# Past states folded on GpSimd, the skip term on the kernel's diagonal, and a new order of inputs and weights

## The chip, the cores and the metric

One Trainium2 chip, eight cores. Each core runs the same program on its own 64 of the 512 tokens; it recomputes what it needs of the past, and no core waits for another. The time is device microseconds of the slowest core, as the median of several runs. TensorE multiplies (PE in the profile; PEld is its weight load), DVE is the vector engine, ACT the scalar engine, POOL is GpSimd, SP is the queue that issues the weight transfers.

## The reference

One layer of a residual block with D = 1024:

```
h = rmsnorm(x);  z = h @ W_in                 # split: u (512) | value v (512) | gate g (512)
y_ssm  = glu(gelu(S5(u)))                     # 32 groups x 16 channels, 64 complex states each, plus D*u
h      = v * sigmoid(g)
y_conv = silu(layernorm(causal_conv31(h)))    # depthwise, width 31
x = x + concat(y_ssm, y_conv) @ W_out
x = x + PEER(rmsnorm(x))                      # 8 heads, top 16 of 128^2 single-neuron experts
out = rmsnorm(x)
```

S5 is a diagonal complex recurrence: the state is multiplied by a power of lambda each frame and takes in B u; the output is the real part of C times the state, plus the skip term D u.

## The kernel before

**S5 in blocks of eight frames.** A core looks at a window of 512 frames, 64 blocks (NSUB) of SUB = 8. The last 8 blocks are its own, the 56 before them (PAST) are past. TensorE makes u, turns it (`sub_inputs`, L645) and multiplies it by a table, which gives each block's contribution z to the 64 complex states (`sub_states`, L658); z stays in PSUM banks 0 to 3, in two halves of 8 pairs of groups. DVE brings the 56 past blocks together (`past_state`, L976, one call for each half): four products with powers of lambda (L984 to L987), a sum over runs of 8 blocks (L989), a difference and a sum that make real and imaginary part of them, then the same with far powers (L995 to L999). `block_states` (L1001) turns the own blocks' z (L1008 to L1014) and scans over them, `own_states` (L1025) spreads the states over the 8 frames of a block, half by half.

**The output y** is built up in PSUM bank 6 by three kinds of product: the skip term (`skip_term`, L706: identity times D u, which also clears the bank), the own inputs through a Toeplitz kernel of eight lags (`own_block`, L712; the kernels come from `own_kernels`, L665, over ACT's copies at L474), and the states (`state_outputs`, L721). The own inputs reach channel-major form by 32 small transposes (`own_inputs`, L676) and ACT's copies (L478); ACT makes D u from them (L484). `y_done` releases the gelu.

**The conv branch.** `conv_product` (L686) makes g and v of the own frames and the halo. ACT takes the sigmoid, DVE multiplies v by it (h, L1044), TensorE turns h (L742, L743), ACT copies it (`hc`), and the 31 taps are products on DVE (channel tiles 2 and 0), ACT (tile 1, 31 instructions) and GpSimd (tile 3, L376), summed by DVE (`tap_sums`, L1054).

**Order.** Each engine's order is written out by hand. TensorE: own kernels, sub inputs, states of both halves, own inputs, the gate product, the value product, skip term, two lags (LAGS_FIRST), the transposes of h, six lags, state outputs of both halves, then the GLU gate and the projections by W_out. SP waits in this order: `sq_added` (first half of W_out), `u_done` (value weights), `z_done` (wq[0] in two parts), `g_done` (wq[3]), `ht_done` (second half of W_out), `v_done` (wq[1]), `cv_done` (wq[2]). These weights are 2 MB each. Behind the mixer come the queries, the routing on DVE, and 64 gathers each of expert rows by GpSimd from two tables (L389, L396).

Of the kernel before, what the change touches and what calls it, by code (L numbers as in the profile page):

```python
# [9 lines left out]

# [15 lines left out]
P = 128  # L26
# [59 lines left out]
REG_C = 21600  # L86
SUM_AT = 3
SUMS_AT = (3, 4, 5)
LAGS_FIRST = 2
# [28 lines left out]
def build(nc, vecs, ssm, wdiag_d, cblk_d, bt_d, xw_d, xc_d, xr_d, winu_d, winc_d, wout_d, wq_d, bd_d, keys_d, g2_d, gf_d, u_tab, v_tab,  # L118
          out_d):
    with ExitStack() as ctx:  # L120
# [47 lines left out]
        winc = reg_a[:, 8192:16384].rearrange("p (h k n) -> p h k n", h=2, k=NC)  # L168
# [7 lines left out]
        z_prod = reg_a[:, 6144:6144 + 4 * HALF * PAST].rearrange("p (i a c) -> p i a c", i=4, a=HALF)  # L176
        reg_b = sb("reg_b", [P, 8192])
        sq = reg_b[:, 0:4096].rearrange("p (k t) -> p k t", k=NC)
# [25 lines left out]
        def cut(n):  # L204
# [27 lines left out]
        uT, u_skip = (cut(CT * OWN).rearrange("p (a t) -> p a t", a=CT) for _ in range(2))  # L232
        s_run, s_far = (cut(4 * HALF * RUNS).rearrange("p (i a q) -> p i a q", i=4, a=HALF) for _ in range(2))
        s_red = cut(4 * HALF).rearrange("p (i a) -> p i a", i=4)
# [23 lines left out]
        cb_in, warm_zero, kernels_zero = sems("cb_in warm_zero kernels_zero")  # L258
        dt_done, exps_done, mag_done, angle_done, trig_done = sems("dt_done exps_done mag_done angle_done trig_done")
        abr_done, abi_done, ceff_done, mask_done = sems("abr_done abi_done ceff_done mask_done")  # L260
        u_done, u_out, nat_out, uto_done, uto_out, skip_done = sems(
            "u_done u_out nat_out uto_done uto_out skip_done")
# [38 lines left out]
        def _(sp):  # L301
# [9 lines left out]
            sp.dma_start(winc[:, 0], winc_d[:, 0]).then_inc(winc_in[0], 16)  # L311
# [37 lines left out]
        def _(pool):  # L349
# [22 lines left out]
            pool.memset(kernel_flat, 0.0).then_inc(kernels_zero, 1)  # L372

# [27 lines left out]
        def _(act):  # L401
# [73 lines left out]

            act.wait_ge(uto_done, 1)
            for j2 in range(2):
                act.activation(  # L478
                    uT.rearrange("p a (c j i) -> p j a c i", c=OWN_SUB, j=2)[:, j2],
                    PS[:, (4, 7)[j2], :].rearrange("p (i a c) -> p a c i", i=HALF_SUB, a=CT)[:, :, 32 - OWN_SUB:32],  # L480
                    ACT.Copy).then_inc(uto_out, 1)
            act.wait_ge(uto_out, 2)
            for a in range(CT):
                act.activation(u_skip[:, a], uT[:, a], ACT.Copy, scale=vec[:, V_D + a:V_D + a + 1]).then_inc(skip_done, 1)  # L484

            act.wait_ge(g_done, 1)
            for i, cols in enumerate((slice(0, H_OWN), slice(H_OWN, H_ALL))):
                act.activation(g_sig[:, cols], PS[:, 4, cols], ACT.Sigmoid, scale=rstd[:, T // P + i:T // P + i + 1]
                               ).then_inc(gs_done, 1)
# [6 lines left out]
            for a in CONV_ORDER:  # L496
                act.activation(cprod[a][:, :, WIDTH], vec[:, V_CB + a:V_CB + a + 1].broadcast_to([P, OWN]), ACT.Copy
                               ).then_inc(cbias_done, 1)
# [65 lines left out]
        def _(pe):  # L564
# [100 lines left out]
            def own_kernels():  # L665

                pe.wait_ge(ceff_done, 1)
                pe.wait_ge(m1_out, 7)
                for a in range(PAIRS):
                    for ri, ab in enumerate((ab_r, ab_i)):  # L670
                        mm = pe.matmul(PS[a % 4 * PW:(a % 4 + 1) * PW, 5, (a // 4) * P:(a // 4 + 1) * P],
                                       c_eff[:, ri, a, :], ab[:, a].rearrange("p j h -> p (j h)"), start=(ri == 0),
                                       stop=(ri == 1), skip_group_check=True)
                mm.then_inc(kt_done, 1)

            def own_inputs():  # L676

                for j in range(HALF_SUB):
                    for a in range(CT):
                        for j2 in range(2):  # L680
                            rows = slice(j2 * 64 + 32, j2 * 64 + 64)
                            mm = pe.transpose(PS[:, (4, 7)[j2], (j * CT + a) * 32:(j * CT + a + 1) * 32],
# [3 lines left out]
            def conv_product(half):  # L686

                pe.wait_ge(winc_in[half], 16)
                if half == 0:
                    pe.wait_ge(xcs_done, 1)  # L690
                    pe.wait_ge(uto_out, 2)
                else:
                    pe.wait_ge(kt_out, 2)
                bank = PS[:, 4 + half, :]
                flags = [dict(start=(k == 0), stop=(k == NC - 1), skip_group_check=True) for k in range(NC)]
                for k in range(NC):
                    for e in range(2):
                        mm = pe.matmul(bank[e * OWN:(e + 1) * OWN, 0:H_OWN], xc[:, k, HALO:XC],  # L698
                                       winc[:, half, k, e * H_OWN:(e + 1) * H_OWN], **flags[k])
                for k in range(NC):  # L700
                    for q in range(4):
                        mm = pe.matmul(bank[q * HALO:(q + 1) * HALO, H_OWN:H_ALL], xc[:, k, 0:HALO],  # L702
                                       winc[:, half, k, q * P:(q + 1) * P], **flags[k])
                mm.then_inc((g_done, v_done)[half], 1)

            def skip_term():  # L706

                pe.wait_ge(kernels_out, QUADS)
                pe.wait_ge(skip_done, CT)
                pe.matmul(PS[:, 6, 0:CT * OWN], ident[:], u_skip.rearrange("p a t -> p (a t)"), start=True, stop=False,  # L710
                          skip_group_check=True)
            def own_block(lags):  # L712

                for lag in lags:
# [6 lines left out]
            def state_outputs(half):  # L721

                pe.wait_ge(e_done, half + 1)
                for a in range(half * HALF, (half + 1) * HALF):
                    for i in range(4):
                        mm = pe.matmul(y_part(a), c_eff[:, i // 2, a, :], own_s[i][:, a, :], start=False,  # L726
                                       stop=(half == 1 and i == 3), skip_group_check=True)
# [16 lines left out]
            own_block(range(LAGS_FIRST, SUB))  # L744
# [125 lines left out]
        def _(dve):  # L870
# [105 lines left out]
            def past_state(half):  # L976
# [6 lines left out]
                            for x in (pr, pi))  # L983
                tt(v4(z_prod[:, 0]), v4(z_r), n_r, ALU.mult)  # L984
                tt(v4(z_prod[:, 1]), v4(z_i), n_i, ALU.mult)
                tt(v4(z_prod[:, 2]), v4(z_r), n_i, ALU.mult)
                tt(v4(z_prod[:, 3]), v4(z_i), n_r, ALU.mult).then_inc(z_read, 1)  # L987
                dve.wait_ge(z_read, half + 1)
                step(dve.tensor_reduce(s_run.rearrange("p i a q -> p (i a q)"),  # L989
                                       z_prod.rearrange("p i a (q r) -> p (i a q) r", r=RUN), AX_X, ALU.add))  # L990
                tt(s_run[:, 0], s_run[:, 0], s_run[:, 1], ALU.subtract)
                step(tt(s_run[:, 2], s_run[:, 2], s_run[:, 3], ALU.add))
                far_r, far_i = (x[:, mine, FAR] for x in (pr, pi))
                for i, (k, far) in enumerate(((0, far_r), (2, far_i), (0, far_i), (2, far_r))):
# [3 lines left out]
                tt(d_r[:, mine, 0], s_red[:, 0], s_red[:, 1], ALU.subtract)  # L998
                step(tt(d_i[:, mine, 0], s_red[:, 2], s_red[:, 3], ALU.add))  # L999

            def block_states():  # L1001
# [12 lines left out]
                step(tt(d_i[:, :, later], d_i[:, :, later], q_1[:, :, later], ALU.subtract))  # L1014
                flat = lambda x: x.rearrange("p a k -> p (a k)")
# [314 lines left out]
```

## Time and profile before

| | |
|---|---|
| median of 3 runs | 339.54 us (339.36 to 342.07) |
| profiled execution | 340.8 us, its span 339.0 us on the slowest core (core 2) |
| spans of the eight cores | 329.6 to 339.0 us |
| busy on core 2 | PE 225.1, DVE 196.8, POOL 157.2, ACT 76.7 us |
| moved by DMA | 91.3 MB, of it 67.1 MB the gathers |

The profile is of one execution. Its times count from the first instruction of the core's program. A timeline row gives start, duration and idle time ahead of it with what ended that; "issue" is idle time for which the profile shows no reason. The granted clock of TensorE is a share of full speed, 1.0 or 0.5.

### The profile page before, as it was taken

How to read it: one execution, taken by the hardware profiler on the slowest of the kernel's cores; microseconds unless marked ns; L12 is line 12 of the kernel's file. 1: busy time of each engine (PE TensorE's matmuls, PEld its weight loads, DVE VectorE, ACT ScalarE, POOL GpSimd, SP SyncE). 2: the span in 40 equal slices, each digit the busy share in tenths (PEclk: the TensorE clock that was granted, in tenths of full speed). 3: DMA queues.
4: the chain of work that ended last, by engine and by line, in shares of the span. 5: the costliest groups of instructions: out<-in, count | busy, mean ns of one | idle time of the engine just before them, and what ended most of it. 6: DMA issues, size and time to landing. Idle time of an engine off the chain costs nothing.

```text
span 339.0 us, 3715 instructions; the slowest of 8 cores (329.6 to 339.0 us)
## 1 busy us (share of the span) xinstructions
PE 225.1 (66%) x1369; PEld 94.2 (28%) x1369; DVE 196.8 (58%) x470; ACT 76.7 (23%) x162; POOL 157.2 (46%) x154
## 2 busy tenths in 40 slices
PE   0999996999987710246684655785566564665874
PEld 0344675789834300001140101141101010110111
DVE  0698822999821777995533795535696533445401
ACT  3591665319651120110010110010110000000101
POOL 7000000001300288788777758777647877763100
PEclk9999998997899965555587555578555555557597
DMA  7998433668563099999999999999999999999921
GB/s 148 315 342 255 161 104 148 247 251 263 236 247 95 0 268 312 321 330 324 335 307 334 332 334 327 340 343 338 307 333 326 337 333 319 330 335 330 349 83 33
DMA packets 23537, 91.31 MB, mean 269 GB/s; under 512 B 2656, under 2 KB 2912, under 8 KB 22368
## 3 DMA queue, kind: packets, MB, share of 16 engines
q0 software_dynamic: 18432, 67.12, 59.5%
q1 hardware_dynamic: 5008, 23.83, 21.0%
q8 instruction: 11, 0.18, 0.2%
q10 hardware_dynamic: 80, 0.13, 0.1%
q14 instruction: 6, 0.05, 0.0%
HBM read 90.81 MB, written 0.26 MB: 269 GB/s over the span
## 4 chain that ended last, share of the span: by engine, by line
DMA 32%; PE 30%; POOL 20%; issue 8%; DVE 7%; ACT 1%; SPq 0%; DVEq 0%; POOLq 0%; ACTq 0%
DMA reg_c<-v_tab_in,eid 19%; POOL reg_c L389 12%; DMA reg_c<-u_tab_in,eid 11%; PE PS L610 9%; POOL reg_c L396 8%; PE PS L860 3%; PE PS L716 2%; PE PS L698 2%; PE PS L768 2%; PE PS L726 2%; DMA reg_a<-winu_in 2%; PE PS L658 2%; PE PS L645 1%; PE PS L815 1%; PE PS L702 1%
## 5 line engine op out<-in xcount | busy, mean ns | idle before, releaser
L860 PE MATMUL PS<-reg_c,reg_b 128*64 128x512 f32 x256 | 110.7, 974 | 86.9 <-DMA reg_c<-v_tab_in,eid 86.8
L1194 DVE SCALAR_TENSOR_TENSOR reg_c<-reg_c,xn 128x1024 f32<-128x1024 f32 x64 | 77.7, 1225 | 74.9 <-DMA reg_c<-u_tab_in,eid 74.8
L389 POOL DMA_INDIRECT reg_c<-u_tab_in,eid x64 | 76.1, 1189 | 55.1 <-DVE eid L1127 36.5
L396 POOL DMA_INDIRECT reg_c<-v_tab_in,eid x64 | 70.8, 1106 | 27.1 <-issue 15.5
L860 PEld LDWEIGHTS PS<-reg_c,reg_b 128*64 128x64 f32 x256 | 19.0, 190 | 174.7 <-DMA reg_c<-v_tab_in,eid 112.9
L376 POOL TENSOR_TENSOR reg_a<-hc,vec 128x1984 f32<-128x1984 f32 x1 | 4.1, 4093 | 76.5 <-DVE reg_a L1050 76.5
L610 PE MATMUL PS<-reg_a 128*128 128x512 f32 x64 | 30.8, 631 | 8.1 <-DMA reg_a<-winu_in 8.1
L548 ACT ACTIVATE gact<-dots 128x4 f32<-128x4 f32 x16 | 3.3, 204 | 119.0 <-DVEq L1229 119.0
L610 PEld LDWEIGHTS PS<-reg_a 128*128 128x128 f32 x64 | 12.4, 203 | 22.8 <-issue 22.1
L815 PE MATMUL PS<-reg_a,x2T 128*64 128x256 f32 x96 | 14.3, 463 | 0.0
L533 ACT ACTIVATE q_sb<-PS,ss 128x256 f32<-128x256 f32 x4 | 1.9, 470 | 43.5 <-PE PS L815 43.5
L815 PEld LDWEIGHTS PS<-reg_a,x2T 128*64 128x64 f32 x96 | 8.5, 172 | 8.2 <-issue 6.1
L1241 DVE TENSOR_TENSOR reg_b<-PS,reg_b 128x512 f32<-128x512 f32 x1 | 0.7, 692 | 14.4 <-ACT reg_b L557 14.4
L1054 DVE TENSOR_REDUCE cv<-reg_a 128x64 f32<-128x2048 f32 x4 | 9.0, 2280 | 0.0
L716 PEld LDWEIGHTS PS<-reg_c 128*128 128x128 f32 x64 | 8.1, 208 | 0.1
L716 PE MATMUL PS<-reg_c 128*128 128x64 f32 (+7 forms) x64 | 8.1, 281 | 0.0
L658 PE MATMUL PS<-reg_a,reg_c 128*64 128x64 f32 x128 | 5.7, 269 | 3.2 <-issue 3.2
L698 PE MATMUL PS<-reg_a,reg_b 128*64 128x256 f32 x64 | 7.3, 382 | 0.6 <-ACT reg_c L478 0.6
L539 ACT ACTIVATE gates<-reg_b,gstat 128x16 f32<-128x16 f32 x4 | 1.2, 307 | 28.7 <-DVEq L1184 21.4
L501 ACT ACTIVATE reg_a<-hc,vec 128x64 f32<-128x64 f32 x31 | 7.6, 394 | 0.0
L1213 DVE TENSOR_TENSOR reg_b<-dup_eye,gates 128x256 f32<-128x256 f32 x16 | 6.8, 424 | 0.6
L409 ACT ACTIVATE reg_a<-reg_a,vec 128x512 f32<-128x512 f32 x8 | 5.7, 711 | 5.1 <-DMA reg_a<-xw_in 3.0
(263 smaller groups left out, 283.7 us busy)
## 6 DMA issues: line engine op xcount, KB each, us to landing
reg_a<-wq_in SPq DMA_DIRECT2D x3, 2048.0 KB, 8.7
reg_a<-winc_in SPq DMA_DIRECT2D x2, 2048.0 KB, 12.7
reg_b<-wout_in SPq DMA_DIRECT2D x2, 2048.0 KB, 9.4
reg_a<-xw_in SPq DMA_DIRECT2D x8, 256.0 KB, 6.2
reg_a<-winu_in SPq DMA_DIRECT2D x8, 256.0 KB, 7.3
reg_c<-wq_in SPq DMA_DIRECT2D x2, 1024.0 KB, 6.9
reg_c<-u_tab_in,eid POOLq DMA_INDIRECT x64, 20.6
reg_c<-v_tab_in,eid POOLq DMA_INDIRECT x64, 21.1
```

The lines of the kernel that those rows point to most:

```text
L389: pool.indirect_dma_start(uring[:, s, :], None, u_tab, bass.IndirectOffsetOnAxis(ap=eid[:, hp, k:k + 1], axis=0)).then_inc(u_full[s], 16)
L396: pool.indirect_dma_start(vring[:, s, :], None, v_tab, bass.IndirectOffsetOnAxis(ap=eid[:, hp, k:k + 1], axis=0)).then_inc(v_full[s], 16)
L501: ins = act.activation(cprod[1][:, :, k], hc[:, 1, C0 + k:C0 + k + OWN], ACT.Copy, scale=vec[:, V_CW + WIDTH + k:V_CW + WIDTH + k + 1])
L610: return pe.matmul(PS[:, j, :], xg[:, k, j * P:(j + 1) * P], winu[:, k, :], start=(k == 0), stop=(k == NC - 1))
L658: mm = pe.matmul(PS[rows, 2 * half + ri, (a % HALF) * NSUB:(a % HALF + 1) * NSUB], m1[:, ri, a, rows], u_sub[:, g, :], start=True, stop=True)
L698: mm = pe.matmul(bank[e * OWN:(e + 1) * OWN, 0:H_OWN], xc[:, k, HALO:XC], winc[:, half, k, e * H_OWN:(e + 1) * H_OWN], **flags[k])
L716: pe.matmul(PS[:, 6, a * OWN:(a + 1) * OWN].rearrange("p (c j) -> p c j", j=SUB)[:, :, lag:SUB], kernels[:, a * SUB + SUB - 1 - lag, :], u ...
L815: mm = pe.matmul(PS[e * OWN:(e + 1) * OWN, hp % 2, 0:2 * P], x2T[:, k, :], wq[hp][:, k, e * 2 * P:(e + 1) * 2 * P], start=(k == 0), stop=( ...
L860: mm = pe.matmul(PS[h * OWN:(h + 1) * OWN, 4, :], v_lhs[:, b % LHS_SLOTS, n % BATCH, :], vring[:, s, h * BANK:(h + 1) * BANK], start=False ...
L1054: dve.tensor_reduce(cv[:, a, :], cprod[a], AX_X, ALU.add).then_inc(cv_done, 1)
L1194: ins = stt(uring[:, s, :], uring[:, s, :], 1.0, xn[:], ALU.mult, ALU.mult, accum_out=dots[:, hp, k:k + 1])
L1213: tt(v_lhs[:, b % LHS_SLOTS], pair_eye[:].rearrange("p (o t) -> p o t", o=1).broadcast_to([P, BATCH, OWN]), gates[:, hp, part].rearrange(" ...
```

## The change

- SP sends the value weights at `sq_added`, into the place of the squares (`reg_b`), and W_out's first half after `v_done`; wq[1] goes with wq[0] at `z_done`, wq[3] behind W_out's second half at `ht_done`.
- `past_state` is split. DVE makes the four products of one half and then of the other (`past_products`); GpSimd makes the difference and the sum in place, before the sums over runs; DVE then sums two planes in place of four (`past_runs`), with the own blocks' products (`block_inputs`) between the two halves, and does the far powers for both halves at once (`past_states`).
- The skip term: GpSimd adds D to the diagonal of the lag-0 kernels. A product of zeros clears the y bank.
- TensorE: own inputs behind the conv products, then the transposes of h, then the whole own block. ACT's and DVE's orders follow: the sigmoid and three bias copies come ahead of the own inputs' copies; h stands between the own states of the two halves.
- The kernel products and the state products go round the four column groups, one product each.

The diff, cut to its core:

```diff
             sp.wait_ge(sq_added, 2)
-            sp.dma_start(wout[:, 0:CT, :], wout_d[:, 0:CT, :]).then_inc(wout_in[0], 16)
-            sp.wait_ge(u_done, 4)
-            sp.dma_start(winc[:, 1], winc_d[:, 1]).then_inc(winc_in[1], 16)
+            sp.dma_start(winc[1], winc_d[:, 1]).then_inc(winc_in[1], 16)
...
-            sp.wait_ge(g_done, 1)
-            sp.dma_start(wq[3], wq_d[3]).then_inc(wq_in[3], 16)
+            sp.dma_start(wq[1], wq_d[1]).then_inc(wq_in[1], 16)
+            sp.wait_ge(v_done, 1)
+            sp.dma_start(wout[:, 0:CT, :], wout_d[:, 0:CT, :]).then_inc(wout_in[0], 16)
             sp.wait_ge(ht_done, 1)
             sp.dma_start(wout[:, CT:NC, :], wout_d[:, CT:NC, :]).then_inc(wout_in[1], 16)
-            sp.wait_ge(v_done, 1)
-            sp.dma_start(wq[1], wq_d[1]).then_inc(wq_in[1], 16)
+            sp.dma_start(wq[3], wq_d[3]).then_inc(wq_in[3], 16)
...
+            skip_diag = xn[:, 0:CT * P].rearrange("p (a m) -> p a m", a=CT)
+            lag_0 = kernels.rearrange("p (a n) m -> p a n m", a=CT)[:, :, SUB - 1]
...
+            pool.wait_ge(pool_chain, 14)
+            pool.wait_ge(kernels_out, QUADS)
+            tt(lag_0, lag_0, skip_diag, ALU.add).then_inc(skip_done, 1)
+            for half in range(2):
+                pool.wait_ge(zp_done, 4 * half + 4)
+                tt(z_prod[half][:, 0], z_prod[half][:, 0], z_prod[half][:, 1], ALU.subtract).then_inc(zf_done, 1)
+                tt(z_prod[half][:, 2], z_prod[half][:, 2], z_prod[half][:, 3], ALU.add).then_inc(zf_done, 1)
...
-                for a in range(half * HALF, (half + 1) * HALF):
+                for first in (half * HALF, half * HALF + QUADS):
                     for i in range(4):
-                        mm = pe.matmul(y_part(a), c_eff[:, i // 2, a, :], own_s[i][:, a, :], start=False,
+                        for a in range(first, first + QUADS):
+                            mm = pe.matmul(y_part(a), c_eff[:, i // 2, a, :], own_s[i][:, a, :], start=False,
...
-            own_inputs()
             conv_product(0)
             conv_product(1)
-            skip_term()
-            own_block(range(LAGS_FIRST))
+            clear_y()
+            own_inputs()
             pe.wait_ge(h_done, 2)
...
-            own_block(range(LAGS_FIRST, SUB))
+            own_block()
             state_outputs(0)
...
-            past_state(0)
-            past_state(1)
+            past_products(0)
+            past_products(1)
+            past_runs(0)
+            block_inputs()
+            step(past_runs(1))
+            dve.sem_inc(runs_done, 1)
+            past_states()
             block_states()
+            own_states(0)
             dve.wait_ge(rstd_done, 1)
             dve.wait_ge(v_done, 1)
...
-            own_states(0)
+            own_states(1)
             dve.wait_ge(hc_done, 2)
             tt(cprod[2][:, :, 0:WIDTH], *taps_of(2), ALU.mult).then_inc(cprod_dve, 1)
-            own_states(1)
```

`past_runs` waits for the two folds of its half (`zf_done`), `own_inputs` for the sigmoids and for DVE's last read of z, `own_block` for the diagonal and for ACT's copies of the own inputs.

## Rows read from the trace of the kernel before

**Rows 1.** Spans of the cores: two of eight.
```profile
core 0: 335.8 us, clock 0.725
...
core 2: 339.0 us, clock 0.714
```
**Rows 2.** Chain that ended last, core 2: start, us, what.
```profile
82.10 6.52 PE PS L726 x128
...
99.23 3.67 PE PS L768 x16
...
116.10 1.13 POOL reg_c L389
```
**Rows 3.** Timeline of GpSimd, core 0: its first gather.
```profile
112.06 1.13 POOL L389 DMA_INDIRECT reg_c<-u_tab_in,eid  x1 [28.42 <-DVE eid L1127]
```
**Rows 4.** Timeline of TensorE, core 2, from the state inputs on.
```profile
51.65 0.34 PE L658 MATMUL PS<-reg_a,reg_c 128*64 128x64 f32 x4
55.22 5.38 PE L658 MATMUL PS<-reg_a,reg_c 128*64 128x64 f32 x124 [3.24 <-issue]
...
62.34 3.67 PE L698 MATMUL PS<-reg_a,reg_b 128*64 128x256 f32 x32 [0.63 <-ACT reg_c L478]
...
73.85 1.89 PE L716 MATMUL PS<-reg_c 128*128 128x64 f32 x16
...
75.92 6.18 PE L716 MATMUL PS<-reg_c 128*128 128x48 f32 x48
```
**Rows 5.** The same timeline on core 0.
```profile
51.66 3.83 PE L658 MATMUL PS<-reg_a,reg_c 128*64 128x64 f32 x124 [1.04 <-issue]
```
**Rows 6.** Timeline of SP, core 2: the value weights' issue.
```profile
45.91 0.33 SPq L322 DMA_DIRECT2D reg_a<-winc_in  x1
```
**Rows 7.** DMA queues, 52.6 to 53.7 us, core 2: packets, MB, share of 16 engines.
```profile
q1 hardware_dynamic: 30, 0.49, 107.2%
q8 instruction: 1, 0.02, 5.0%
```
**Rows 8.** Timeline of DVE, core 2, from the first product to h.
```profile
57.71 0.62 DVE L984 TENSOR_TENSOR reg_a<-PS,reg_c 128x448 f32<-128x448 f32 x1 [5.25 <-PE PS L658]
...
59.96 2.02 DVE L989 TENSOR_REDUCE reg_c<-reg_a 128x224 f32<-128x1792 f32 x1
...
62.40 0.60 DVE L995 TENSOR_TENSOR reg_c<-reg_c 128x56 f32<-128x56 f32 x4
...
63.73 0.62 DVE L984 TENSOR_TENSOR reg_a<-PS,reg_c 128x448 f32<-128x448 f32 x1
...
69.76 0.27 DVE L1008 TENSOR_TENSOR reg_c<-PS,reg_c 128x112 f32<-128x112 f32 x1
...
71.10 0.42 DVE L1016 TENSOR_TENSOR_SCAN reg_c<-reg_c 128x128 f32<-128x128 f32 x1
...
73.64 0.74 DVE L1044 SCALAR_TENSOR_TENSOR reg_b<-PS,rstd,reg_b 128x256 f32<-128x256 f32 x2 [0.33 <-PE PS L702]
74.29 2.49 DVE L1034 TENSOR_TENSOR reg_c<-reg_c 128x512 f32<-128x512 f32 x4
```
**Rows 9.** Timeline of TensorE, core 2: one column group, then four in turn.
```profile
45.81 2.02 PE L671 MATMUL PS<-reg_c 128*32 128x128 f32 x64
...
65.94 1.95 PE L702 MATMUL PS<-reg_a,reg_b 128*32 128x128 f32 x64
```
**Rows 10.** DMA issues, 70 to 92 us, core 2: count, size, us to landing.
```profile
reg_a<-wq_in SPq DMA_DIRECT2D x1, 2048.0 KB, 15.4
```
**Rows 11.** Timeline of GpSimd, core 2.
```profile
2.07 0.19 POOL L360 MEMSET mean_w<- 128x128 f32 x1
...
83.62 4.09 POOL L376 TENSOR_TENSOR reg_a<-hc,vec 128x1984 f32<-128x1984 f32 x1 [76.45 <-DVE reg_a L1050]
```
**Rows 12.** Timeline of ACT, core 2: the copies of the kernels.
```profile
51.32 4.27 ACT L474 ACTIVATE reg_c<-reg_c 32x1024 f32<-32x1024 f32 x4
```
**Rows 13.** Windows by clock, L726 alone, core 2: stretch, PE, PEld, clock, DMA, GB/s.
```profile
82.50:87.00 4.50, 4.50 (x86) 4.50 (x86) 0.50 0.97 342
```

More of the change, by code:

```diff
@@ L479, in _ @@
                     uT.rearrange("p a (c j i) -> p j a c i", c=OWN_SUB, j=2)[:, j2],
-                    PS[:, (4, 7)[j2], :].rearrange("p (i a c) -> p a c i", i=HALF_SUB, a=CT)[:, :, 32 - OWN_SUB:32],
+                    PS[:, (4, 0)[j2], :].rearrange("p (i a c) -> p a c i", i=HALF_SUB, a=CT)[:, :, 32 - OWN_SUB:32],
                     ACT.Copy).then_inc(uto_out, 1)
[L482 to L489, printed above, removed]
             act.wait_ge(ht_done, 1)
@@ L494, in _ @@
                            ).then_inc(hc_done, 1)
-            for a in CONV_ORDER:
-                act.activation(cprod[a][:, :, WIDTH], vec[:, V_CB + a:V_CB + a + 1].broadcast_to([P, OWN]), ACT.Copy
-                               ).then_inc(cbias_done, 1)
+            bias_term(3)
             act.wait_ge(hc_done, 2)
@@ L668, in own_kernels @@
                 pe.wait_ge(m1_out, 7)
[L669 to L673, printed above, removed]
+                for first, ri, q in itertools.product(range(0, PAIRS, QUADS), range(2), range(QUADS)):
+                    a, ab = first + q, (ab_r, ab_i)[ri]
+                    mm = pe.matmul(PS[a % 4 * PW:(a % 4 + 1) * PW, 5, (a // 4) * P:(a // 4 + 1) * P],
+                                   c_eff[:, ri, a, :], ab[:, a].rearrange("p j h -> p (j h)"), start=(ri == 0),
+                                   stop=(ri == 1), skip_group_check=True)
                 mm.then_inc(kt_done, 1)
             def own_inputs():
+                pe.wait_ge(gs_done, 2)
+                pe.wait_ge(z_read, 3)
                 for j in range(HALF_SUB):
@@ L702, in conv_product, with clear_y, own_block @@
                         mm = pe.matmul(bank[q * HALO:(q + 1) * HALO, H_OWN:H_ALL], xc[:, k, 0:HALO],
-                                       winc[:, half, k, q * P:(q + 1) * P], **flags[k])
+                                       winc[half][:, k, q * P:(q + 1) * P], **flags[k])
                 mm.then_inc((g_done, v_done)[half], 1)
[L706 to L710, printed above, removed]
+            def clear_y():
+                pe.wait_ge(zeros_done, 1)
+                pe.wait_ge(sq_out, 3)
+                pe.matmul(PS[:, 6, 0:CT * OWN], ident[:], zeros.rearrange("p a t -> p (a t)"), start=True, stop=False,
                           skip_group_check=True)
-            def own_block(lags):
-                for lag in lags:
+            def own_block():
+                pe.wait_ge(skip_done, 1)
+                pe.wait_ge(uto_out, 2)
+                for lag in range(SUB):
                     for a in range(CT):
@@ L983, in past_state, with past_runs, past_states @@
                             for x in (pr, pi))
[L984 to L994, printed above, removed]
+                tt(v4(z_prod[half][:, 0]), v4(z_r), n_r, ALU.mult).then_inc(zp_done, 1)
+                tt(v4(z_prod[half][:, 1]), v4(z_i), n_i, ALU.mult).then_inc(zp_done, 1)
+                tt(v4(z_prod[half][:, 2]), v4(z_r), n_i, ALU.mult).then_inc(zp_done, 1)
+                tt(v4(z_prod[half][:, 3]), v4(z_i), n_r, ALU.mult).then_inc(zp_done, 1)
+                dve.sem_inc(z_read, 1)
+            def past_runs(half):
+                dve.wait_ge(zf_done, 2 * half + 2)
+                runs = s_run.rearrange("p i a q -> p i (a q)")[:, :, half * HALF * RUNS:(half + 1) * HALF * RUNS]
+                return dve.tensor_reduce(runs, z_prod[half][:, 0:4:2].rearrange("p i a (q r) -> p i (a q) r", r=RUN), AX_X,
+                                         ALU.add)
+            def past_states():
+                far_r, far_i = (x[:, :, FAR] for x in (pr, pi))
+                for i, (k, far) in enumerate(((0, far_r), (1, far_i), (0, far_i), (1, far_r))):
                     ins = tt(s_far[:, i], s_run[:, k], far, ALU.mult)
@@ L997, in past_state, with block_inputs @@
                 step(dve.tensor_reduce(s_red, s_far, AX_X, ALU.add))
[L998 to L1001 removed]
+                tt(d_r[:, :, 0], s_red[:, 0], s_red[:, 1], ALU.subtract)
+                step(tt(d_i[:, :, 0], s_red[:, 2], s_red[:, 3], ALU.add))
+            def block_inputs():
                 later = slice(1, SUB)
```

50 lines of the change are left out of this document (34 added, 16 removed).

## The prediction

> **What bounds the kernel now.** I read the cores' spans first, then the chain of work that ended last, then the timelines of the stretch that the change touches. The spans differ: core 2 ends last at 339.0 us, core 0 at 335.8 [rows 1]. From its first expert gather (116.10 us) to its end core 2 takes 222.9 us, core 0 (from 112.06) 223.7 [rows 1 to 3]. A core that starts its gathers 4.0 us earlier thus ends 3.2 us earlier, so I take what is won before the first gather to arrive at the end. The change touches nothing behind it. In front of it the chain runs through TensorE: state outputs (L726) until 88.6, then gelu, gate, projections, queries, first routing [rows 2]. So the question is when L726 ends.
>
> The timeline of TensorE shows a hole ahead of it: four products of the state inputs (L658) run at 51.65, the other 124 from 55.22, after 3.24 us of "issue", which no semaphore explains [rows 4]. On core 0 the same hole, behind the same four products, is 1.04 us [rows 5]. What falls together with it: one 16 KB packet of queue q8 ("instruction") moved between 52.6 and 53.7, while queue q1 kept the DMA engines full (107%) [rows 7]. That q1 traffic is the second half of the conv weights, 2 MB that SP issues at 45.91 [rows 6]. I read the hole as TensorE waiting for its next block of code, queued behind weights. The 124 products then take 5.4 us instead of the 3.8 of core 0 [rows 4, 5].
>
> From 57.71 DVE is busy until the state scans end at 73.31, waits 0.33 us for the conv product, and makes h by 74.38 [rows 8]. TensorE runs the two conv products from 62.34 and the own block from 73.85, with the transposes of h between lags 1 and 2 [rows 4].
>
> **The change, part by part (core 2).**
>
> *Value weights behind the squares.* The 2 MB now leave at `sq_added`, where the first half of W_out went, ahead of all that stands at 45.91, and SP issues nothing more until `z_done`. If the hole is what I take it for, it goes: a pair of weight load and matmul takes 30 ns at full clock (128 columns, 64 in 1.95 us on L702 [rows 9]; I take the same for 64 columns), so 64 of them from 51.65 give the first half of z by 53.6 and the second by 55.6. DVE starts at 53.75 instead of 57.71: **-3.96**. The bounds are that, and 0 if the hole has another cause. What SP sends instead: both first query weights (4 MB) at `z_done`, W_out's first half after the value product, its second half and the last query weights after the transposes of h. Of two 2 MB transfers issued together the second landed after 15.4 us [rows 10]; at that pace 8 MB from 55.6 have W_out's second half there by 87. It was wanted at 99.23 [rows 2], with all won at 95. Nothing for it: the 8 us of cover would have to go first.
>
> The Trainium skill speaks against this step: "Runtime: NRT & Kernel Launch", section "Instruction fetch mechanics", says that a sequencer fetches its next 16 KB block while it executes the present one, and that crossing a boundary is mostly hidden. By that the hole would not be code, and the step would give 0 in place of 3.96; the q8 packet inside the hole and the full q1 beside it are why I go the other way.
>
> *Own inputs behind the conv products.* Between L658's end (60.60) and the conv products (62.34) stand the 32 transposes and ACT's copies [rows 4]: 1.74 us less ahead of them. The conv products (11.0 us, 62.34 to 73.31) then end at 66.6, the product of zeros that clears the y bank, as large as the skip product (0.54, 73.31 to 73.85), at 67.1, the transposes under 1.74 us later, by 68.9. This wins only if h is not later; it is.
>
> *Past states folded on GpSimd.* The products take 2.2 us a half (57.71 to 59.96) [rows 8]: 53.75 to 58.2 for both, nothing between them. GpSimd's only elementwise row is 4.09 us for 1984 columns, 2.06 ns a column, and its 128-column memset takes 0.19 us, so no large fixed cost [rows 11]. Its five operations: the diagonal (512 columns, 1.06 us) can't start before ACT has copied the kernels, 55.6 [rows 12], then four folds of 448 columns, 0.92 us and 0.1 for the semaphore each. First half folded at 58.9, second at 60.9. The run sums cost 2.02 us a half for four planes [rows 8], 1.05 for two. On DVE: 0.8 us idle until 59.0, run sums 60.05, block inputs (69.76 to 71.10) 61.4, run sums 62.45, the far products and sums for both halves at once (1.33 us for one half, 62.40 to 63.73; 1.33 at least, 2.66 at most, I take 1.75, since eight short instructions are mostly fixed cost) 64.2, scans (71.10 to 73.31) 66.4, own states of one half (2.49) 68.9, h (0.74) 69.65 [rows 8]. From first product to h that is 15.9 us against 16.67: **-0.77**. DVE is rid of 3.7 us of work, but h now stands behind 2.4 us of own states and 0.8 of waiting. Bounds: GpSimd in time for everything, 0.8 less; five operations that cost a fixed 4.09 us each, 15 more.
>
> *h ahead of the whole own block.* Before, two lags (1.72 us) ran while h was made, and the last lag ended 7.65 us behind h (74.38 to 82.03). Now the three transposes of h (under 0.5) and all eight lags (1.72 + 6.11) follow it [rows 4]: **+0.8**. ACT's four skip copies go, and its bias copies move ahead of its wait for the own inputs; behind that wait stand only the copies of h, which need h's transposes anyway: nothing for both, as long as ACT's 31 tap products end before DVE wants them, and those move with h.
>
> *Round-robin order of kernel and state products.* Same tile shape, four products in a row on one column group (L671): 2.02 us for 64; changing group each time (L702): 1.95 [rows 9]. At full clock the order is worth 1 ns each, **-0.1** in all. "TensorEngine Tiling (Array Packing)" of the Trainium skill, section "Key Properties", has different tiles load and multiply in parallel; its section "Theoretical Speedup" gives up to 4x for 32 columns. By that L726's 6.52 us would be 1.6, an estimate, and the sum 4.9 lower; the two rows show no such gap between the orders.
>
> Sum: -3.96 - 0.77 + 0.8 - 0.1 = **-4.0 us**; L726 ends at 84.6 instead of 88.6. DVE's conv products stay in their order behind h and start 4.7 us earlier, so they don't come to bind. The profiled execution took 340.8 us (span 339.0), 1.3 more than the median of the runs shown, 339.54; I subtract from the median: **335.5**. Core 0, with 1.04 us of hole, wins about 1.1 and ends at 334.7, next to core 2's 335.0 [rows 1, 5]: much more than 4 can't be won while core 0 stays.
>
> **Rivals.**
> - *The hole stays* (not code, or code that is late anyway). For it: core 0 has a hole too, and 1.04 us may be a floor. The other terms cancel: 339.5.
> - *The low clock comes earlier.* At a granted clock of 0.50 (1.2 GHz) L726 had 86 pairs in 4.5 us, 52 ns each [rows 13], against 30 at 1.0 [rows 9]: 0.42 us lost per us. The narrow products of the own block ran just before. Now that block comes behind tiny transposes and up to a us of waiting for h. If the 0.50 begins 3.3 us earlier in it, it costs 1.4: 336.9.
> - *Round robin pays at the low clock.* Rows 9 are at 1.0. If the 52 ns are one column group's queue and not issue, 86 pairs save 22 ns each, 1.9 us: 333.6.
> - *GpSimd is late* (the other side). Its five operations gate DVE's second run sums, wanted at 61.4. At 1.93 us each instead of 1.0 the 4.0 us are eaten, at 2.6 us the time is 343. The one long row [rows 11] speaks against it; but it is the only one, and a far shape.
>
> **Chances.** As summed 0.45 (334.0 to 337.0); earlier low clock 0.17; round robin at low clock 0.13; hole stays 0.13; GpSimd late 0.12, a third of it beyond +1%. A measurement of this kernel can tell about 1% from no change. Below 336.1 lie three quarters of the first, all of the third and a little of the second: faster 0.50. Above 342.9 lies 0.04: slower. The rest, 0.46, is within 1%. The range runs from round robin with 0.8 us of play to just under the hole that stays: 332.8 to 339.0. Outside are GpSimd late and half of the hole's case.
>
> **What would show it.** L658 in one piece of 128 products at a clock of 1.0, z done near 55.6: the first term is right; an "issue" gap there, wrong. Folds of 0.9 to 1.1 us and DVE's first reduction waiting under 1 us for them: right on GpSimd. h near 69.7, the own block behind it, L726 ending near 84.6, its pairs 52 ns at 0.50 and 30 at 1.0: right on the rest. What would make it wrong most: the hole at another place (4 MB at `z_done` meet a later block of code), or gathers that take longer when all cores start together.

## The result: 0.7% slower, where 1.2% faster was forecast

The changed kernel took 342.51 us (median of 20 runs, 339.98 to 351.83) beside 340.55 for the kernel before (20 runs, 337.95 to 345.32): ratio 1.0069, 95% interval 1.0046 to 1.0092. The ratios here leave out executions in which the cores of one die ran slower at a lower clock. Forecast were 335.5 us and a range up to 339.0. The profiled execution took 341.5 us. Its spans, two of eight cores:

```profile
core 0: 338.7 us, clock 0.718
...
core 2: 338.9 us, clock 0.716
```

Core 2 stands where it stood (339.0 before), core 0 is 2.9 us longer [rows 1]. Core 2 had the large hole and core 0 the small one [rows 4, 5]: so something was won on the one, and about as much lost on all. The timeline of TensorE on core 2 (start, duration, line, tiles, idle time ahead):

```profile
52.29 3.95 PE L675 MATMUL PS<-reg_a,reg_c 128*64 128x64 f32 x128
...
67.63 1.18 PE L701 MATMUL PS<-ident,reg_a 32*128 32x32 f32 x32
70.91 0.44 PE L763 MATMUL PS<-ident,reg_b 128*128 128x128 f32 x2 [2.10 <-DVE reg_b L1081]
...
71.29 13.49 PE L737 MATMUL PS<-reg_c 128*128 128x64 f32 x64
84.71 3.64 PE L748 MATMUL PS<-reg_c 128*32 128x64 f32 x128
```

The state inputs (L675) are one piece of 128, without the hole of [rows 4]. The own inputs (L701) end at 68.8, and TensorE then stands still for 2.10 us until h (L1081) is there. The own block (L737) takes 13.49 us, where it had 1.89 and 6.18 [rows 4]. The state outputs (L748) take 3.64 where they had 6.52 [rows 2]. They end at 88.35 instead of 88.62, so nearly all that the hole gave is gone again. The same stretch by windows (stretch, its length; busy time and number of instructions of PE, PEld, DVE, ACT, POOL; granted clock; share of the DMA engines; GB/s):

```profile
66.00:70.00 4.00, 2.80 (x74) 2.16 (x66) 3.90 (x11) 0.45 (x2) 0.00 (x0) 1.00 0.98 295
70.00:74.00 4.00, 3.09 (x18) 3.10 (x18) 4.00 (x8) 2.51 (x11) 0.00 (x0) 0.68 0.96 324
74.00:80.00 6.00, 6.00 (x30) 6.00 (x30) 5.97 (x4) 5.98 (x25) 2.33 (x1) 0.50 0.99 330
80.00:86.00 6.00, 6.00 (x72) 5.97 (x75) 4.23 (x2) 0.94 (x1) 1.78 (x1) 0.50 1.02 344
```

The granted clock falls to 0.50 as the own block begins and stays there through all of it. The own block of the kernel before, the same view of core 2:

```profile
73.80:82.00 8.20, 8.20 (x68) 8.17 (x67) 8.20 (x12) 5.88 (x27) 0.00 (x0) 0.90 0.70 242
```

On the eight cores the fall now comes at 69.3 to 71.9 us, between 1.7 us ahead of the own block and 1.7 us into it, and the 0.50 lasts 14 to 24 us. In the kernel before it came 4.9 to 8.1 us into the block.

DVE and GpSimd on core 2 (two timelines):

```profile
54.42 0.62 DVE L1005 TENSOR_TENSOR reg_a<-PS,reg_c 128x448 f32<-128x448 f32 x1 [1.32 <-PE PS L675]
...
59.88 1.09 DVE L1015 TENSOR_REDUCE reg_c<-reg_a 128x112 f32<-128x896 f32 x1 [1.12 <-POOL reg_a L388]
...
67.70 2.50 DVE L1065 TENSOR_TENSOR reg_c<-reg_c 128x512 f32<-128x512 f32 x4
70.12 0.73 DVE L1081 SCALAR_TENSOR_TENSOR reg_b<-PS,rstd,reg_b 128x256 f32<-128x256 f32 x2
...
91.08 0.42 DVE L1100 TENSOR_TENSOR reg_c<-reg_c 128x256 f32<-128x256 f32 x1 [6.85 <-ACT reg_c L527]
```
```profile
56.38 1.27 POOL L383 TENSOR_TENSOR reg_c<-reg_c,xn 128x512 f32<-128x512 f32 x1 [47.95 <-ACT reg_c L490]
57.61 1.14 POOL L387 TENSOR_TENSOR reg_a<-reg_a 128x448 f32<-128x448 f32 x1
...
60.91 1.15 POOL L388 TENSOR_TENSOR reg_a<-reg_a 128x448 f32<-128x448 f32 x1
```

GpSimd's folds take 1.14 us, DVE waits 1.12 us for them, and h comes at 70.85, behind 2.5 us of own states. Later DVE stands idle for 6.85 us before it takes up the gelu's output (L1100): the work it was rid of is work it had time for, as long as the own block is that long.

### The profile page after: what moved, and what is told of

It is laid out like the page before. It is cut to its first block, busy times and chain, and to the rows that moved or that the text cites. A ratio compares the mean times of both kernels' runs of the same rounds, so it can differ in the third digit from the quotient of the medians.

```text
span 339.4 us, 3714 instructions; the slowest of 8 cores (333.5 to 339.4 us)
## 1 busy us (share of the span) xinstructions
PE 223.4 (66%) x1369; PEld 96.8 (29%) x1369; DVE 192.8 (57%) x459; ACT 75.9 (22%) x158; POOL 159.5 (47%) x161
## 4 chain that ended last, share of the span: by engine, by line
PE 31%; DMA 23%; POOL 18%; DVE 12%; issue 10%; ACT 3%; another core or an unknown queue 1%; SPq 0%; POOLq 0%; DVEq 0%; ACTq 0%
DMA reg_c<-v_tab_in,eid 17%; POOL reg_c L405 9%; POOL reg_c L412 7%; PE PS L881 7%; PE PS L627 6%; PE PS L737 4%; PE PS L836 4%; DMA reg_c<-u_tab_in,eid 3%; DMA reg_c<-ssm_in 2%; PE PS L789 2%; DVE reg_c L1230 2%; ACT reg_c L490 1%; PE PS L748 1%; PE PS L622 1%
## 5 line engine op out<-in xcount | busy, mean ns | idle before, releaser
L881 PE MATMUL PS<-reg_c,reg_b 128*64 128x512 f32 x256 | 106.2, 946 | 83.0 <-DMA reg_c<-v_tab_in,eid 54.0
L405 POOL DMA_INDIRECT reg_c<-u_tab_in,eid x64 | 68.9, 1077 | 59.4 <-DVE eid L1163 36.8
L412 POOL DMA_INDIRECT reg_c<-v_tab_in,eid x64 | 73.3, 1145 | 33.9 <-issue 14.6
L383 POOL TENSOR_TENSOR reg_c<-reg_c,xn 128x512 f32<-128x512 f32 x1 | 1.3, 1270 | 48.0 <-ACT reg_c L490 48.0
L737 PEld LDWEIGHTS PS<-reg_c 128*128 128x128 f32 x64 | 13.8, 333 | 0.0
L737 PE MATMUL PS<-reg_c 128*128 128x64 f32 (+7 forms) x64 | 13.7, 397 | 0.0
L836 PE MATMUL PS<-reg_a,x2T 128*64 128x256 f32 x96 | 13.2, 426 | 0.0
L1245 DVE SCALAR_TENSOR_TENSOR gates<-gates,gstat,gact 128x4 f32<-128x4 f32 x16 | 3.5, 222 | 12.6 <-issue 6.5
L836 PEld LDWEIGHTS PS<-reg_a,x2T 128*64 128x64 f32 x96 | 7.8, 155 | 7.3 <-issue 4.9
L846 PE MATMUL PS<-ident,q_sb 128*128 128x128 f32 x8 | 2.0, 337 | 11.2 <-issue 6.9
L1277 DVE TENSOR_TENSOR reg_b<-PS,reg_b 128x512 f32<-128x512 f32 x1 | 0.7, 691 | 13.3 <-ACT reg_b L574 13.3
```

The costliest lines, as they stand in the source:

```text
L405: pool.indirect_dma_start(uring[:, s, :], None, u_tab, bass.IndirectOffsetOnAxis(ap=eid[:, hp, k:k + 1], axis=0)).then_inc(u_full[s], 16)
L412: pool.indirect_dma_start(vring[:, s, :], None, v_tab, bass.IndirectOffsetOnAxis(ap=eid[:, hp, k:k + 1], axis=0)).then_inc(v_full[s], 16)
L737: pe.matmul(PS[:, 6, a * OWN:(a + 1) * OWN].rearrange("p (c j) -> p c j", j=SUB)[:, :, lag:SUB], kernels[:, a * SUB + SUB - 1 - lag, :], u ...
L836: mm = pe.matmul(PS[e * OWN:(e + 1) * OWN, hp % 2, 0:2 * P], x2T[:, k, :], wq[hp][:, k, e * 2 * P:(e + 1) * 2 * P], start=(k == 0), stop=( ...
L881: mm = pe.matmul(PS[h * OWN:(h + 1) * OWN, 4, :], v_lhs[:, b % LHS_SLOTS, n % BATCH, :], vring[:, s, h * BANK:(h + 1) * BANK], start=False ...
```

## The experiments

Each ratio is to runs of the kernel before on the same chip. The table is worked out from the timelines of one profiled execution each, as means over the cores in us: TensorE's own block, its state outputs, from their end to the first gather, and the first gather's start. Where some cores showed a granted clock of 0.81, they are left out of the means.

| kernel | own block | state outputs | to gather | first gather | ratio (95%) |
|---|---|---|---|---|---|
| before | 8.6 | 6.3 | 27.6 | 114.1 | 1 |
| after | 13.2 | 3.6 | 27.8 | 115.0 | 1.0069 (1.0046 to 1.0092) |
| b1: before + weights | 8.0 | 6.1 | 27.9 | 110.1 | 0.9856 (0.9764 to 0.9947) |
| b2: before + round robin | 8.5 | 3.4 | 29.6 | 113.6 | 0.9978 (0.9927 to 1.0029) |
| b3: before + both | 8.1 | 3.4 | 30.0 | 110.0 | 0.9903 (0.9857 to 0.9949) |
| a1: after + filler | 8.8 | 3.5 | 28.6 | 113.2 | 1.0067 (1.0009 to 1.0126) |
| a2: after, two lags first | 11.9 | 3.5 | 27.6 | 111.6 | 1.0051 (1.0003 to 1.0099) |
| a3: after, old order of states | 13.3 | 6.2 | 27.5 | 117.6 | 1.0147 (1.0061 to 1.0234) |
| a4: after, h first | 9.0 | 3.6 | 27.9 | 109.4 | 0.9892 (0.9846 to 0.9938) |
| c1: a4 again | 8.9 | 3.6 | 28.2 | 108.9 | 0.9835 (0.9774 to 0.9895) |
| c2: a4, two lags first | 12.4 | 3.6 | 27.9 | 112.4 | 0.9940 (0.9902 to 0.9979) |
| c3: b1 again | | | | | 0.9835 (0.9779 to 0.9891) |
| d1: c2, zeros behind inputs | 8.5 | 3.5 | 28.0 | 107.6 | 0.9855 (0.9816 to 0.9895) |
| d2: after, inputs ahead | 9.0 | 3.6 | 28.2 | 111.2 | 0.9953 (0.9908 to 0.9997) |

(Left out: in a1 cores 0 to 3, at 0.81 from 59 to 63 us on; in a2 and a3 cores 2 and 3, from 63 us on; in d2 cores 6 and 7, from 60.7 us on; and all of c3's, where four cores had it, two of them from 24 us on.)

Two theories stood after the first look at the trace. Theory 1: standing still for h, right behind transposes of 32 columns, takes TensorE's clock down for the whole own block. Theory 2: the narrow own block would lose its clock wherever it stood once all eight lags run in a row.

**a1_fill: full products in place of the wait.** They add work whose result nothing reads.

```diff
             own_inputs()
+            pe.wait_ge(misc_in, 64)
+            for _ in range(5):
+                pe.matmul(PS[:, 3, :], ident[:], bd[:].rearrange("p a m -> p (a m)"), start=True, stop=True)
             pe.wait_ge(h_done, 2)
```

> The changed kernel with five dense products (identity times the GLU weights, 512 columns each, into the dead bank 3) between the own inputs' transposes and the wait for h, so that TensorE has work in the 2.1 us in which it stood still. Nothing of the computation changes. Theory 1 (the stretch of tiny transposes and waiting takes the clock down before the own block): the granted clock stays 1.0 into the own block, which takes 7.3 to 9 us instead of 13.4, and the time falls by 4 to 5.5 us against the changed kernel, to 2.5 to 4 under the kernel before. Theory 2 (the own block's narrow products lose the clock by themselves, and the gap only chooses when): the clock falls within some 3 us of the own block's start, the block takes 11 to 12 us, and the time falls by no more than 1.5 us, so it stays at the level of the kernel before.

The five products made ten passes, 4.56 us instead of the 2.1 that were to be filled, so the own block began late. Core 5, timeline of TensorE, then the windows of core 0 and of core 5:

```profile
68.40 4.56 PE L763 MATMUL PS<-bd,ident 128*128 128x512 f32 x10
...
73.13 7.53 PE L737 MATMUL PS<-reg_c 128*128 128x64 f32 x64
```
```profile
70.00:74.00 4.00, 4.00 (x9) 1.70 (x8) 2.06 (x4) 0.00 (x0) 0.00 (x0) 0.81 0.99 344
```
```profile
70.00:74.00 4.00, 4.00 (x19) 2.29 (x17) 3.01 (x7) 0.67 (x4) 0.00 (x0) 1.00 1.01 324
```

On cores 4 to 7 the clock held until 76 to 80 us and the block took 7.5 to 10.0 us: theory 1. On cores 0 to 3 it was 0.81 already from 59 to 63 us on, ahead of the filler. Core 5 runs all eight lags in a row in 7.53 us, so theory 2 falls as it was put. Something of it is left: core 5's clock fell as well, at 79.9 us, just ahead of the block's end. For theory 1 the run speaks on one die only, and as a remedy the filler fails: the ratio, 1.0067, is that of the changed kernel.

**a2_lags_first: two lags ahead of the wait, as before the change.**

```diff
             own_inputs()
+            own_block(range(2))
             pe.wait_ge(h_done, 2)
...
-            own_block()
+            own_block(range(2, SUB))
```

> The changed kernel with two lags of the own block ahead of the wait for h, as the kernel before has them; the other six behind the transposes of h. Theory 1 (the gap): most of the wait is filled with the two widest lags, the clock falls 3 us later than in the changed kernel at the earliest, the block ends 3 to 5 us earlier: time 2 to 3 us under the kernel before. Theory 2 (the narrow products): what is won is only the 1.7 us of the two lags that no longer stand behind h; time 0 to 1 us under the kernel before.

The own block still takes 11.9 us in the mean. Core 6 alone kept its clock until 74.9 and was at its first gather by 107.0. What idle time was left ahead of the block is told under c2.

**b1_winc, b2_round_robin, b3_winc_rr: the kernel before with one part alone, or two.** b1 takes from the diff the value weights' time and place, and the later sending of W_out's first half; the query weights keep their waits. b2 takes the order of the state products, b3 both.

> The kernel before with one part of the change alone: the value weights go at the squares into the place of the squares, W_out's first half behind the value product; the query weights keep their waits. If the hole ahead of the 124 products of the state inputs is code that waits behind 2 MB of weights: no hole on any core, z done 1.0 to 4.8 us earlier (each core by its own hole), the clock at 1.0 through them, and the time falls by 2.5 to 4 us. If the hole is a fixed cost of crossing a block of code: it stays at 1 us or more on all cores and the time falls by under 2 us; if it has another cause: no change.

> The kernel before with the state outputs alone in the round-robin order (the own kernels keep theirs). The runs so far: the old order took 5.8 to 6.9 us and the new one 3.5 to 3.6 at a clock of 0.5. If the order is worth that much at a low clock: state outputs 3.3 to 3.7 us, the time 2 to 3 us under the kernel before. If it pays only together with the other parts: under 0.5 us.

> The kernel before with the two parts of the change that paid: value weights behind the squares and round-robin state outputs; DVE, GpSimd and the order of TensorE as before. If both hold and add up: no hole, state outputs 3.3 to 3.7 us, first gather 5 to 7 us earlier than before, time 333 to 335.5. If the round robin is worth nothing where the clock is low for only 3.4 us: 336.5, as with the weights alone.

b1 is 1.4% faster by itself. Core 0's TensorE shows the own block at full clock, lags 1 and 2, then the six others, then the state outputs:

```profile
66.83 1.89 PE L715 MATMUL PS<-reg_c 128*128 128x64 f32 x16
...
68.89 5.42 PE L715 MATMUL PS<-reg_c 128*128 128x48 f32 x48
74.25 5.85 PE L725 MATMUL PS<-reg_c 128*32 128x64 f32 x128
```

The round robin makes the state outputs 2.6 to 2.9 us shorter in b2 and b3, but the way from their end to the first gather is 2 us longer in both. b3, core 0, TensorE and DVE:

```profile
77.24 3.24 PE L726 MATMUL PS<-reg_c 128*32 128x64 f32 x128
82.46 1.08 PE L759 MATMUL PS<-reg_c,bd 128*128 128x64 f32 x8 [1.98 <-issue]
```
```profile
80.25 6.67 DVE L1054 TENSOR_REDUCE cv<-reg_a 128x64 f32<-128x2048 f32 x3
86.84 0.42 DVE L1064 TENSOR_TENSOR reg_c<-reg_c 128x256 f32<-128x256 f32 x1
```

DVE comes from its tap sums straight to the gelu's output (L1064), with no idle ahead. In the kernel before it waited there on this core:

```profile
87.27 0.43 DVE L1064 TENSOR_TENSOR reg_c<-reg_c 128x256 f32<-128x256 f32 x1 [1.19 <-ACT reg_c L510]
```

DVE has become the later one, and what TensorE won goes into waiting for it.

**a3_no_round_robin: the changed kernel with the old order of the state products.**

> The changed kernel with the state outputs in the old order, four products (eight instructions with both passes) in a row on one column group. If the order is what took them from 6.5 to 3.6 us at a clock of 0.5: they take 6.5 to 6.9 us again and the time rises by 2.9 to 3.3 us against the changed kernel, to about 5 over the kernel before. If something else shortened them: under 0.5 us of change.

The state outputs take 6.2 instead of 3.6 us, and the first gather is 2.4 us later than on the same six cores of the changed kernel (117.6 against 115.2). The median is 347.07. Behind a late own block the order is worth nearly its full size in this trace, since DVE waits there anyway; the ratios, 1.0147 and 1.0069, have intervals that overlap.

**a4_h_first: h ahead of the own states of both halves.**

```diff
-            own_states(0)
             dve.wait_ge(rstd_done, 1)
             ...
+            own_states(0)
             own_states(1)
```

> The changed kernel with one step of DVE's order undone: h ahead of the own states of both halves instead of between them. h is then made at about 68.5 instead of 70.9, just as the own inputs' transposes end, so TensorE does not stand still ahead of the transposes of h; no product is added. If the standing still ahead of the own block takes the clock down (theory 1): the clock falls 3 us or more into the own block instead of at its start, the block takes 8 to 10.5 us instead of 12.1 to 13.7, and the first gather comes 4 to 6 us earlier on each core, 2.4 of it from h alone. If the narrow products lose the clock by themselves (theory 2): the block takes 11.5 us or more and the gain is the 2.4 us.

The one moved call brings the own block to 9.0 us and the median to 337.34. TensorE on core 0:

```profile
66.96 0.44 PE L763 MATMUL PS<-ident,reg_b 128*128 128x128 f32 x2
67.23 0.27 PE L764 MATMUL PS<-ident,reg_b 128*128 128x128 f32 x1
67.66 8.72 PE L737 MATMUL PS<-reg_c 128*128 128x64 f32 x64 [0.15 <-ACT reg_c L505]
```

No wait for h is left, and the clock holds until 72.7 to 76.4 us. On seven cores that is 4.5 us or more into the block. Core 1 is an exception that theory 1 does not cover: its clock fell 1.8 us into the block, which took 12.17 us:

```profile
70.92 12.17 PE L737 MATMUL PS<-reg_c 128*128 128x64 f32 x64 [0.16 <-ACT reg_c L505]
```

**c1_h_first_again, c2_h_first_lags, c3_winc_again: is the rest worth anything?** c2 is a4 with the edit of a2.

> The changed kernel with h ahead of both halves of the own states on VectorE, the same kernel as in a4_h_first, once more beside the next two. What is asked of the three: once h is no longer late, is the rest of the change (GpSimd folds, round robin, D on the diagonal, own inputs behind the conv products) worth anything over the moved value weights alone? Theory A (each part has its worth once the own block keeps its clock): this kernel has the state outputs 3 us shorter and VectorE 3.7 us less to do than the weights alone, so it ends 2 to 3 us ahead of c3_winc_again, near 334 beside a before of 340. Theory B (what is won behind the own block is given back: the gather stage is longer when the cores arrive together, and the slowest core sets the end): the two are within 1 us, both 1.0 to 1.5% under before.

> As c1_h_first_again, and two lags of the own block ahead of TensorE's wait for h, as in the kernel before. Theory A (standing still ahead of the own block is what takes its clock): on cores whose own inputs end before h is there some idle is left in c1; with the lags in it the own block is at 1.0 on all cores for its first 4 us, no core has an own block over 10 us, and the first gather is about 1 us earlier than in c1: ratio to before 0.985 to 0.99. Theory B (with h early there is no idle left to fill): no difference from c1 that can be measured, own block 7 to 10 us in both.

> The kernel before with only the value weights behind the squares (and W_out's halves behind them), the same kernel as in b1_winc, on the chip of c1 and c2. Theory A: ratio to before 0.985 to 0.99, 2 to 3 us behind c1. Theory B: same ratio, within 1 us of c1.

c1 and c3 end on the same ratio, 0.9835: with h early the whole change is worth what the moved weights alone are worth (theory B), as far as intervals of 0.6% to either side can tell. c2 was to be the same as c1 or a little better, and is a point worse; both theories missed it. Core 7, TensorE, then its windows:

```profile
65.85 1.17 PE L701 MATMUL PS<-ident,reg_a 32*128 32x32 f32 x32
67.66 3.10 PE L737 MATMUL PS<-reg_c 128*128 128x64 f32 x16 [0.63 <-ACT reg_c L505]
...
71.20 10.25 PE L737 MATMUL PS<-reg_c 128*128 128x48 f32 x48
```
```profile
67.00:71.00 4.00, 3.37 (x21) 3.37 (x20) 4.00 (x8) 0.45 (x2) 0.00 (x0) 0.66 1.01 324
71.00:75.00 4.00, 4.00 (x21) 4.00 (x20) 3.45 (x3) 3.56 (x16) 0.00 (x0) 0.50 0.98 315
```

With the lags first nothing stands between the transposes of the own inputs and ACT's copies of them: 0.63 us of waiting, where a4 had the transposes of h and 0.15. The clock falls at 68.3. In a2 the same 0.63 us was there. One core of eight kept its clock all the same, in a2 core 6 and here core 1, both with the same order and the same wait; why is not shown.

**d1_zeros_behind_inputs: that wait filled with work which is there anyway.**

```diff
-            clear_y()
             own_inputs()
+            clear_y()
             own_block(range(2))
```

> c2_h_first_lags with one pair of lines swapped: the product of zeros that clears the y bank runs behind the 32 transposes of the own inputs instead of ahead of them, so its 0.70 us stand where TensorE waited 0.63 us for ScalarE's copies. No work is added. Theory A (0.63 us of waiting between the transposes and the own block took the clock in c2; in a4 and c1 the transposes of h stood there and 0.15 us were left): the wait is under 0.1 us, the clock falls 3 us or more later than in c2 (behind S + 22), the own block is back from 12.4 us to 8 to 9, the first gather from 112.4 to near 109. Theory B (two lags of the own block, with h's transposes in their middle, are bad for the clock in themselves when transposes of 32 columns run just ahead): own block 11 to 13 us as in c2.

```profile
65.22 1.18 PE L701 MATMUL PS<-ident,reg_a 32*128 32x32 f32 x32
66.32 0.70 PE L728 MATMUL PS<-reg_c,ident 128*128 128x256 f32 x2
67.03 1.96 PE L737 MATMUL PS<-reg_c 128*128 128x64 f32 x16
...
69.17 5.42 PE L737 MATMUL PS<-reg_c 128*128 128x48 f32 x48
74.52 3.39 PE L748 MATMUL PS<-reg_c 128*32 128x64 f32 x128
```
```profile
67.00:71.00 4.00, 4.00 (x38) 4.00 (x37) 4.00 (x8) 1.63 (x8) 0.00 (x0) 1.00 1.02 324
71.00:75.00 4.00, 4.00 (x62) 3.98 (x65) 4.00 (x3) 4.00 (x19) 0.00 (x0) 0.98 0.98 324
```

Again core 7; the first of the two calls begins at 65.22 us in both runs. The two changed places, and the six lags take 5.42 us instead of 10.25; the clock falls at 74.9. The median is 334.84. Against both kernels this is the better version: 1.45% under the one before, and 0.9855 / 1.0069 = 0.979 of the changed one. That it is faster than b1 the ratios don't tell.

**d2_inputs_ahead: the changed kernel with the own inputs, and ACT's copies of them, back ahead of the conv products, h still late.**

> The changed kernel with the 32 transposes of the own inputs, and ScalarE's two copies of them, back ahead of the conv products, where the kernel before has them; h stays late and all lags stay behind it. TensorE then comes to its wait for h straight from the conv products and the product of zeros, and still waits 1 to 1.7 us there. Theory A (the wait alone takes the clock): the own block still runs at 0.50 from its start, 12 to 13.5 us, ratio to before as for the changed kernel, 1.0 to 1.01. Theory B (it takes the wait and the narrow transposes together): the clock falls only inside the own block, which takes 8 to 10 us, and the time is under the one before: 0.985 to 0.995.

Core 0, TensorE:

```profile
69.11 0.44 PE L762 MATMUL PS<-ident,reg_b 128*128 128x128 f32 x2 [1.23 <-DVE reg_b L1080]
...
69.50 10.23 PE L736 MATMUL PS<-reg_c 128*128 128x64 f32 x64
```

A wait of 1.23 us straight behind full products leaves the clock up until 73.3; on the six cores the block takes 7.6 to 10.2 us. So it is the wait together with the narrow transposes (theory B). The wait here is also shorter than the changed kernel's 2.10 us; against its length as the cause speaks c2, where 0.63 us sufficed, but no run has 2.1 us of waiting straight behind full products. The ratio, 0.9953, is a little above the range of that theory: h is still late, and that alone is worth nearly 2 us (from the first state input to the own block 19.0 us in the mean, 17.2 in c1).

## Why the prediction was wrong

*The hole (-3.96): right.* It is gone on all cores, and b1 isolates it: moving the weights takes the hole away. DVE starts 3.29 us earlier on core 2, where the state inputs begin 0.64 us later. The DMA queues of core 2 between 52.6 and 54.0 us in the changed kernel:

```profile
q8 instruction: 1, 0.02, 4.8%
q14 instruction: 1, 0.01, 1.7%
```

The same kind of 16 KB packet lands there while L675 runs on; what is missing beside it is q1 [rows 7]. The products are one piece where no weights fill the queues; that TensorE waited for code in that packet is read from the queue's name and the time, and not shown. "Runtime: NRT & Kernel Launch" of the Trainium skill, section "Instruction fetch mechanics", calls the crossing of a 16 KB boundary mostly hidden. If the hole was such a crossing, it was not hidden here: 3.24 us on core 2 [rows 4]. Mean over the cores, from the first state input to the last: 6.6 us before, 4.0 after.

*GpSimd and DVE's order: nearly right.* The diagonal 1.27 us (1.06 forecast), folds 1.14 (1.0 with the semaphore), DVE's wait 1.12 (0.8); h at 70.85 against 69.65, of which 0.64 is a later start of the state inputs on this core. So TensorE's wait for h, 0.75 us by the prediction's times (68.9 to 69.65), became 2.10. 'GpSimd late' did not happen.

*h ahead of the whole own block (+0.8): the step that failed.* It counted the block at the length it had with its clock up, 8.3 us with the transposes, and took the wait ahead of it for idle time alone. It took 13.49. At 1.0 one of its pairs of weight load and product takes 7.53 / 64 = 118 ns (a1, core 5), at 0.50 13.49 / 64 = 211 ns. The four runs that took away the wait or the transposes in front of it (a4, c1, d1, d2) brought the block back to 8.5 to 9.0 us in the mean. The kernel before had shown the like: behind the hole of [rows 4] the narrow state inputs ran at 0.50 (L658 alone, core 2: stretch, PE, PEld, clock, DMA, GB/s), which is why they took 5.38 us; the prediction gave that length and not its cause.

```profile
56.50:59.90 3.40, 3.40 (x70) 3.40 (x68) 0.50 0.00 0
```

*The rival 'low clock earlier' named the place and mis-sized it.* It put the beginning 3.3 us earlier, in the end of the block, and priced the loss at 0.42 us per us for the state outputs: 1.4 us. The fall came about 6 us earlier, around the block's start, and cost 4.6 us of own block in the mean (13.2 against 8.6).

*Round robin (-0.1): wrong, and its rival right at 0.50.* 3.64 / 128 = 28 ns a pair at 0.50, where [rows 13] have 52; 2.7 us in the mean. But it is not the clock that hid this in [rows 9]: at 1.0 the order pays as well. The state products alone at 1.0 (stretch, PE, PEld, clock, DMA, GB/s), in the old order (kernel before, core 2) and in the new one (b3, core 0):

```profile
87.25:88.50 1.25, 1.25 (x40) 1.20 (x36) 1.00 0.98 419
```
```profile
77.24:78.01 0.77, 0.77 (x55) 0.77 (x59) 1.00 1.14 319
```

That is 31 ns a pair in the old order and 14 in the new one. [rows 9] have products of 128 columns, the state products 64: the step that failed here is the price carried over from the wider ones. For the kernel products, which have 128, it held: they took 1.95 us in the new order (core 2) and 2.02 in the old [rows 9]. "TensorEngine Tiling (Array Packing)" of the Trainium skill, section "Key Properties", lets different tiles load and multiply in parallel. For the 64 columns the traces agree at both clocks, and for 128 they show next to no gain.

*The sum.* First gather, mean over the cores: own block begins 1.2 us earlier, takes 4.6 longer, state outputs 2.7 shorter, the way to the gather 0.2 longer: +0.9, as measured (115.0 against 114.1). The rivals were priced as alternatives, and two of them came together. None but 'GpSimd late' gave a time above that of the kernel before.

*What a won microsecond brings.* In front of the gathers it does arrive in d1: its first gather is 6.5 us earlier, its cores' mean end 5.7 us (328.7 against 334.4). In the changed kernel the mean stretch from first gather to end was 1.9 us longer (222.2 against 220.3; 220.5 to 222.7 in the others of the table). So of the 2.8 us by which its cores end later in the mean (337.2 against 334.4), the account above covers 0.9. Why the rest is there stays open: no run was made for it. That the cores start their gathers close together, the sign of being wrong that the prediction named, does not explain it: in c1 they start within 3.4 us, in the changed kernel within 5.9, and c1's stretch was 220.9.

## What to carry to other kernels

An order on TensorE is not only a sum of durations: narrow products behind a short wait may run at half clock as a whole, so look for the granted clock of the stretch that follows whenever a wait is moved, and put full products that are needed anyway into it. A hole without a releaser in a stretch of long straight code, with a big transfer on the queues, is a reason to move the transfer. And a gain on one engine is worth what the next later engine leaves of it: the round robin brought nothing in b3, and 2.4 us of first gather in the changed kernel (a3). And a price holds for the shape it was read from: products of 128 columns did not show what the order does for 64.

## Hardware behaviour that was not expected

- 0.63 us of waiting behind 1.17 us of narrow transposes, with the narrow own block behind it, sufficed for the granted clock to fall to 0.50 (1.2 GHz) by the next lags (c2, on seven cores of eight; 12.4 us of own block in the mean); with the 0.70 us product of zeros in its place it stayed at 1.0 (2.4 GHz) for 6.6 us more on the same core (d1). A wait of 1.23 us behind full products (d2, core 0) did not bring it down at once. Later it fell in every run: on each core the granted clock had come down to 0.50 by the end of the state outputs, so the order settles when and not whether.
- Once down, it stayed down through 13 us of back-to-back narrow products: PE was busy 6.00 of 6.00 us from 74 to 80 at 0.50.
- State products of 64 columns that change column group each time take 28 ns a pair at 0.50 (after, core 2) and 14 at 1.0 (b3, core 0); four in a row on one group take 52 [rows 13] and 31 (before, core 2).
- Some cores showed a granted clock of 0.81, on all four cores of a die (a1) or on two of them (a2, a3, d2, two on each die in c3). The full products that a1 adds are not shown to be the reason: there the 0.81 began at 59 to 63 us and they run from 67.5 us on, and a2, a3, c3 and d2 have it without them.
